# Value mixing of a decoder step on eight cores: all eight heads in one sweep, x turned by fp32r matmuls with a unit matrix

## The chip, the cores and the metric

One program runs on the 8 cores of one Trainium2 chip; each core computes 64 of the 512 prompt tokens and one sample. Times are device microseconds of the slowest core, the median of several runs. Core 3 is the slowest in the profile, and its page and rows are shown where no other core is named. PE is TensorE (PEld its weight loads), DVE VectorE, ACT ScalarE, POOL GpSimd, SP the engine that issues most DMAs.

## What is computed

One layer of a decoder with two mixers that share an input projection, cut to what matters here:

```
xn = rmsnorm(x, g_mix);  q, k, v, u = split(xn @ w_in)       # D = 2048, 8 heads of 128
a  = softmax(mask(rope(q) @ rope(k).T * scale))               # two maps per head
w  = a[0] - lam * a[1]                                        # 64 own tokens x 512 keys
o  = rmsnorm(w @ v, g_sub) * (1 - lam_init)
h  = x + concat([o, pool_mixer(u)]) @ w_out
h  = h + (silu(gate) * up) @ w_down          # gate, up = split(rmsnorm(h, g_ffn) @ w_gate_up)
h  = h + sigmoid(rmsnorm(h, g_ple) @ w_ple_gate) * (p @ w_ple_proj)
y  = rmsnorm(h, g_final);  k, v and the pooling state are outputs too
```

Every core needs the keys of all 512 tokens, and so computes them all. For the values it uses w @ (xn @ Wv) = (w @ xn) @ Wv: it first mixes the rows of x by the probabilities of a head (for its 64 tokens only) and then multiplies by that head's value weights.

## The kernel before, in words

All weights come in one stream of 198 chunks of 1 MB (128 x 2048 fp32), each read once, into numbered raw slots; slots become free late in the front and join the turn (FIRST_LOADS, LAST_LOADS). SP issues the stream strictly in order and waits for the slot of each chunk. For precision each chunk is split: ACT writes the high part in fp32r (high_half, L865), DVE the rest (low_part, L386), each in two halves, into 2 split slots, later 3 (SPLIT_SWITCH). A product is three matmuls: high x high, high x low, low x high. x, h, the probabilities and the mixed rows are split alike. Every engine has its order written out by hand; the loops call high_to(n) and low_to(n) where the parts up to chunk n are to be made. A semaphore wait holds all that is queued behind it on its engine.

The order of TensorE:

1. Chunks 0 and 1: two tiles of keys (L521), which need all of x. Then own queries (rows_chunk, L468 to L470: x or h stationary with 66 columns, the weights moving with 512), x_stats, key tiles 2 to 7 (tile, L486), own rows of u for the pooling, and the pooled half of the output projection ("wo", 8 chunks, key tile 7 in their middle). Between them go the scores (L590, L591: q3 is laid out so that in half 0 only rows 0 to 63 are not zero and in half 1 only rows 64 to 127), the turns of the probabilities (prob_turns, L613), and past_products on DVE, which multiplies the gathered pages of cached keys.
2. Values, 32 steps g (VP0 on, chunks 32 to 39). turn_rows(g), in the first 16 steps only: 8 fp32 transposes (L507) of 128x128 turn the high and low parts of 128 features of x back to rows of tokens; ACT (nat_high) and DVE (nat_low) copy them over x. mix_rows(g) (L649): 12 matmuls, the turned x stationary, moving the probabilities of four heads (256 columns). ACT and DVE split the result (mixed_part). project_values(g) (L669, L670): for each of four heads a weight tile of 128x128 stationary, moving both parts of the own and the mixed rows in one access pattern (264 columns), then the high parts under the low weights (132). Steps 0 to 15 are heads 0 to 3, steps 16 to 31 heads 4 to 7; so x is mixed twice. The sample's work on its cached values (weigh, join_pages, sample_values, L682) stands in the second sweep.
3. Output projection of o (chunks WA0 to WA0+7, banks WO_BANKS), with the norm of o (o_square, o_sums, o_sqrt, o_norm, o_scale, o_low; once per four heads) in front and inside, and then per quarter of h: h_add (L1553), h_square, h_turns (L507, products), h_scale (L1560), h_high, h_low. The first gate chunk needs the first quarter of h.
4. Gate/up (88 chunks), down (44), the gated input (18), all with 66 stationary columns and 512 moving; then the last norm and y.

Of the kernel before, what the change touches and what calls it, by code (L numbers as in the profile page):

```python
# [20 lines left out]
ALU = mybir.AluOpType  # L21
# [6 lines left out]
P = 128  # L28
NC = 8
D = 2048  # L30
KD = D // P
# [32 lines left out]
PIECES = KD // 4  # L64

# [10 lines left out]
        + [("key", 6)] + [("wo", i) for i in range(4)] + [("key", 7)] + [("wo", i) for i in range(4, 8)])  # L76
# [4 lines left out]
SWEEPS = 2  # L81
DT = SWEEPS * KD
# [33 lines left out]
NAT_READ = {11: 4, 12: 8, 13: 12, 3: 12, 4: 16, 5: 16, 6: 16}  # L116
# [28 lines left out]
SPLIT_SWITCH = WA0  # L145


def split_slot(c):

    return c % 2 if c < SPLIT_SWITCH else (2, 0, 1)[(c - SPLIT_SWITCH) % 3]  # L150
# [75 lines left out]
def layer(nc, x_t, x_rows, p_t, weights, w_pool, vectors, gain_final, const, rope, rope_own, mask, band,  # L226
          page_rows, state, cache_k, cache_v, y_out, k_out, v_out, u_out):
    with ExitStack() as ctx:
        def sb(name, shape, dt=F32, where=ctx):
# [3 lines left out]
                 "h_landed h_pooled dups_zeroed gfin_landed p_landed out_done y_stored u_stored "  # L233
# [6 lines left out]
                 "nat_turned nat_high nat_low xw_ready xw_high xw_low xw_used acc_copied acc_freed v_scaled v_sample v_weighed "  # L240
# [16 lines left out]
        with ExitStack() as front:  # L257
            xl = sb("x_low", [P, KD * T], F32R, where=front)
        wh_b = sb("w_high2", [P, CH], F32R)
        wl_b = sb("w_low2", [P, CH], F32R)  # L260
        raw_b = sb("raw_late", [P, 2 * CH])
# [3 lines left out]
        with ExitStack() as front:  # L265
# [4 lines left out]
        xo = sb("own_split", [P, 2, XO], F32R)  # L270
        keys = sb("keys", [P, 2 * XP])
        wide = sb("wide", [P, CH + 2 * T])
# [25 lines left out]
            + [keys[:, i * XP:(i + 1) * XP] for i in range(2)] + [wide[:, 0:CH], qbd[:, :]] \  # L298
            + [raw_h[:, i * CH:(i + 1) * CH] for i in range(3)] \
            + [qu[:, :], wt[:, :]]  # L300
        tabs = wide[:, CH:CH + 2 * T]
# [4 lines left out]
        ah = acts[:, 0:n_act].rearrange("p (k t) -> p k t", k=FF)  # L306
        al = acts[:, n_act:2 * n_act].rearrange("p (k t) -> p k t", k=FF)
# [10 lines left out]
        o_root = wide[:, CH:CH + NH * R]  # L318
# [4 lines left out]
        gfin = qbd[0:R, :]  # L323
# [84 lines left out]
        def mixed_sum(g):  # L408

            return ps[:, 6 + g % 2, 0:4 * OWN].rearrange("p (h n) -> p h n", h=4)  # L410
# [1388 lines left out]
```

## Time and profile before

| | us |
|---|---|
| median of 3 runs | 833.02 (832.72 to 835.5) |
| the profiled execution | 830.51 |
| its span, core 3, the slowest | 827.8 |
| spans of cores 0 to 7 | 819.0 to 827.8 |

From the page of the profile:

```profile
PE 776.1 (94%) x4005; PEld 539.9 (65%) x4005; DVE 615.8 (74%) x707; ACT 497.7 (60%) x601; POOL 22.2 (3%) x32
PE   4889999999899996879999999999999999999995
PEclk9898999999999997888988889888888898998988
DMA  8979534739622448977999999999999999999960
```

The first line is busy time, share of the span and instructions of each engine. Below, the span is cut into 40 slices of 20.7 us, and each digit is a share in tenths: of busy time, of the granted TensorE clock, of the DMA engines' busy time. Slices 1 to 11 are the part up to the values, 11 to 16 the two sweeps, 17 and 18 the output projection, the others the long stage of rows. A busy TensorE is not one at its peak: the ends of its matmuls are modelled, and a matmul is recorded longer than the distance to the next one's start.

### The profile page before, as it was taken

What the parts mean: (1) busy time and instruction counts of PE and PEld (TensorE: products, weight loads), DVE (VectorE), ACT (ScalarE), POOL (GpSimd) and SP (SyncE); (2) the same over time, 40 slices, a digit from 0 to 9 for tenths busy, and PEclk for the clock granted to TensorE, in tenths of its full rate; (3) what the DMA queues carried; (4) which work ended last, traced back from release to release, by engine and by line L of the source; (5) the groups of instructions that cost most, each with busy time, mean ns of one, the idle gap of its engine ahead of it and who ended that gap; (6) DMA issues with size and microseconds to landing.
All of it is one profiled execution on the core that took longest, in us unless ns stands there. A gap on an engine that the chain in (4) does not pass through costs nothing.

```text
span 827.8 us, 10479 instructions; the slowest of 8 cores (819.0 to 827.8 us)
## 1 busy us (share of the span) xinstructions
PE 776.1 (94%) x4005; PEld 539.9 (65%) x4005; DVE 615.8 (74%) x707; ACT 497.7 (60%) x601; POOL 22.2 (3%) x32
## 2 busy tenths in 40 slices
PE   4889999999899996879999999999999999999995
PEld 4867877777599996435555555555555555555553
DVE  3988587565665574678877888787888877978795
ACT  4865443444343442558776767776676776767874
POOL 1120000100000100000000000000000000000000
PEclk9898999999999997888988889888888898998988
DMA  8979534739622448977999999999999999999960
GB/s 255 318 222 299 185 124 150 225 122 315 214 96 103 150 163 271 287 260 247 339 347 341 338 337 346 344 341 331 340 346 340 340 339 343 338 338 336 340 221 26
DMA packets 35332, 221.79 MB, mean 268 GB/s; under 512 B 3790, under 2 KB 4060, under 8 KB 10448
## 3 DMA queue, kind: packets, MB, share of 16 engines
q1 hardware_dynamic: 33044, 212.79, 76.5%
q0 software_dynamic: 2240, 8.35, 3.5%
q8 instruction: 31, 0.51, 0.2%
q14 instruction: 17, 0.14, 0.1%
HBM read 219.65 MB, written 1.47 MB: 267 GB/s over the span
## 4 chain that ended last, share of the span: by engine, by line
PE 81%; DVE 12%; ACT 3%; DMA 2%; issue 1%; SPq 0%; ACTq 0%; DVEq 0%
PE banks L468 20%; PE banks L469 19%; PE banks L470 19%; PE banks L486 7%; DVE w_low L386 5%; PE banks L649 5%; PE banks L507 3%; PE banks L669 2%; PE banks L521 2%; DMA raw<-in_x_t 2%; ACT w_high L865 1%; PE banks L670 1%; PE banks L591 1%; PE banks L590 1%; PE banks L613 1%
## 5 line engine op out<-in xcount | busy, mean ns | idle before, releaser
L468 PE MATMUL banks<-w_high,activations 128*66 128x512 f32 x592 | 246.2, 416 | 0.0
L469 PE MATMUL banks<-w_low,activations 128*66 128x512 f32 x592 | 245.4, 415 | 0.0
L470 PE MATMUL banks<-w_high,activations 128*66 128x512 f32 x592 | 245.4, 415 | 0.0
L386 DVE TENSOR_TENSOR w_low<-raw,w_high 128x1024 fp32r<-128x1024 f32 x146 | 173.2, 1219 | 28.6 <-ACT w_high L865 27.7
L865 ACT ACTIVATE w_high<-raw 128x1024 fp32r<-128x1024 f32 x146 | 148.7, 1052 | 48.3 <-PE banks L470 15.6
L470 PEld LDWEIGHTS banks<-w_high,activations 128*66 128x66 f32 x592 | 86.7, 146 | 60.2 <-issue 0.6
L468 PEld LDWEIGHTS banks<-w_high,activations 128*66 128x66 f32 x592 | 86.7, 146 | 59.0 <-issue 1.3
L469 PEld LDWEIGHTS banks<-w_low,activations 128*66 128x66 f32 x592 | 86.9, 147 | 58.2 <-issue 0.4
L386 DVE TENSOR_TENSOR w_low<-raw_late,w_high 128x1024 fp32r<-128x1024 f32 x52 | 61.7, 1220 | 13.8 <-ACT w_high L865 13.8
L386 DVE TENSOR_TENSOR w_low<-raw_probs,w_high 128x1024 fp32r<-128x1024 f32 x52 | 61.4, 1219 | 9.9 <-ACT w_high L865 9.9
L386 DVE TENSOR_TENSOR w_low<-keys,w_high 128x1024 fp32r<-128x1024 f32 x48 | 56.1, 1218 | 5.4 <-ACT w_high L865 5.3
L865 ACT ACTIVATE w_high<-raw_late 128x1024 fp32r<-128x1024 f32 x52 | 53.4, 1053 | 9.2 <-PE banks L470 9.2
L865 ACT ACTIVATE w_high<-raw_probs 128x1024 fp32r<-128x1024 f32 x52 | 52.8, 1051 | 8.9 <-PE banks L470 8.9
L865 ACT ACTIVATE w_high<-keys 128x1024 fp32r<-128x1024 f32 x48 | 49.5, 1056 | 14.5 <-PE banks L470 14.5
L468 PE MATMUL banks<-w_high,own_split 128*66 128x512 f32 (+1 forms) x96 | 41.0, 427 | 12.6 <-DVE w_low L386 6.3
L386 DVE TENSOR_TENSOR w_low<-qu_rows,w_high 128x1024 fp32r<-128x1024 f32 x34 | 40.8, 1220 | 5.3 <-ACT w_high L865 5.1
L865 ACT ACTIVATE w_high<-qu_rows 128x1024 fp32r<-128x1024 f32 x34 | 35.2, 1054 | 15.2 <-PE banks L486 7.6
L1026 ACT ACTIVATE own_split<-banks 128x256 fp32r<-128x256 f32 x32 | 12.3, 386 | 52.8 <-PE banks L649 52.7
L486 PE MATMUL banks<-x_high,w_high 128*128 128x258 f32 x192 | 42.1, 301 | 1.0 <-DVE w_low L386 1.0
L386 DVE TENSOR_TENSOR w_low<-wide,w_high 128x1024 fp32r<-128x1024 f32 x32 | 38.3, 1221 | 6.4 <-ACT w_high L865 6.3
L470 PE MATMUL banks<-w_high,own_split 128*66 128x512 f32 (+1 forms) x96 | 39.6, 412 | 0.0
L469 PE MATMUL banks<-w_low,own_split 128*66 128x512 f32 (+1 forms) x96 | 39.5, 412 | 0.0
(238 smaller groups left out, 1162.0 us busy)
## 6 DMA issues: line engine op xcount, KB each, us to landing
raw<-in_weights SPq DMA_DIRECT2D x72, 1024.0 KB, 12.1
raw_late<-in_weights SPq DMA_DIRECT2D x26, 1024.0 KB, 14.9
raw_probs<-in_weights SPq DMA_DIRECT2D x26, 1024.0 KB, 15.5
keys<-in_weights SPq DMA_DIRECT2D x24, 1024.0 KB, 14.8
qu_rows<-in_weights SPq DMA_DIRECT2D x17, 1024.0 KB, 14.8
wide<-in_weights SPq DMA_DIRECT2D x16, 1024.0 KB, 13.5
queries<-in_weights SPq DMA_DIRECT2D x12, 1024.0 KB, 13.3
raw_x_high<-in_weights SPq DMA_DIRECT2D x3, 1024.0 KB, 11.3
```

What stands on the lines that cost most here:

```text
L386: eng.tensor_tensor(wls[s][:, q], raws[raw_slot(RAW_OF["w", c])][:, q], whs[s][:, q].bitcast(F32), ALU.subtract).then_inc(S["w_low"], 1)
L468: nc.tensor.matmul(out, hi, wh, start=first, stop=False)
L469: nc.tensor.matmul(out, hi, wl, start=False, stop=False)
L470: return nc.tensor.matmul(out, lo, wh, start=False, stop=last)
L486: ins = nc.tensor.matmul(ps[:, b + a, 0:HT], w, x[:, k, a * HT:(a + 1) * HT], start=k == 0 and w is wh and x is xh3, stop=k == KD - 1 and ...
L507: return nc.tensor.transpose(out, in_, ident[0:n, 0:n])
L521: ins = nc.tensor.matmul(ps[:, 2 * t + a, 0:HT], w, x[:, k, a * HT:(a + 1) * HT], start=k == 0 and w is wh and x is xh3, stop=k == KD - 1 ...
L590: nc.tensor.matmul(ps[:, bank, :], q3[:, a, i % 2, :], kt[:, a, 0:SEQ], start=True, stop=False)
L649: ins = nc.tensor.matmul(ps[:, 6 + g % 2, 0:4 * OWN], w[:, dt, at], x[:, 4 * s:4 * s + 4, n, :], start=n == 0 and w is xh3 and x is wt_h, ...
L669: nc.tensor.matmul(ps[:, i, 0:4 * R], whs[slot][:, at], both_moving(dt, g, i), start=dt == 0, stop=False)
L865: nc.scalar.activation(whs[split_slot(c)][:, q], raws[raw_slot(r)][:, q], ACT.Copy).then_inc(S["w_high"], 1)
L1026: nc.scalar.activation(mixed_part(g, 0), mixed_sum(g), ACT.Copy).then_inc(S["xw_high"], 1)
```

## The change

- scores is called once for each pair of key tiles and multiplies only the 64 rows of each half that aren't zero.
- The probabilities of all eight heads are ready before the first sweep. turn_rows uses plain matmuls in fp32r, x stationary and a unit matrix in fp32r moving. mix_rows moves 512 columns (eight heads), in 16 steps and not in 32. Of its result the heads 0 to 3 are split as before, the heads 4 to 7 (kept_part) over the part of x that is no longer needed.
- The second sweep has only project_values, from two tensors (own_moving, kept_moving), so with four matmuls per head in place of two.
- The sample's softmax, weigh, join_pages and sample_values move from the second to the first sweep; the norm of o for heads 0 to 3 goes beside the second sweep. sample_values moves 56 columns of ones and not 2.
- Order of x and w at the start, of x_stats, of key tile 7, of the low parts around them; a Sqrt with no use of its own loads ACT's table early.
- h_turns one chunk later, h_scale, h_high and h_low two steps later than h_add.
- Four more raw slots (RAW_ALL 20), slots 11 to 13 in use longer, other times for the first loads; the third split slot from VP0+5 on. The high and low parts of the activation lie by group (ahl).

The core of the diff:

```diff
-        + [("key", 6)] + [("wo", i) for i in range(4)] + [("key", 7)] + [("wo", i) for i in range(4, 8)])
+        + [("key", 6)] + [("wo", 0), ("wo", 1), ("key", 7)] + [("wo", i) for i in range(2, 8)])
-STREAM = [("x", 0), ("w", 0), ("x", 1), ("x", 2), ("w", 1), ("x", 3)] + [("w", c) for c in range(2, CHUNKS)]
+STREAM = [("x", 0), ("w", 0), ("x", 1), ("w", 1), ("x", 2), ("x", 3)] + [("w", c) for c in range(2, CHUNKS)]
-RAW_ALL = 16
-BEGIN_SLOTS = (0, 1, 2, 7, 14, 8, 15)
-FIRST_LOADS = {28: 9, 29: 14, VP0 + 5: 10, VP0 + 13: 11, VP0 + 15: 12, VP0 + 17: 13, VP0 + 18: 3, VP0 + 20: 4,
-               VP0 + 21: 5, VP0 + 22: 6, VP0 + 26: 7, VP0 + 27: 8}
-LAST_LOADS = {10: DN0 + 30, 11: GU0 + 6, 12: GU0 + 6, 13: GU0 + 6}
+RAW_ALL = 20
+BEGIN_SLOTS = (0, 1, 2, 14, 18, 19, 15)
+FIRST_LOADS = {28: 9, 29: 14, VP0 + 5: 10, VP0 + 8: 3, VP0 + 10: 7, VP0 + 11: 8, VP0 + 12: 4, VP0 + 15: 5, VP0 + 16: 6,
+               VP0 + 18: 11, VP0 + 20: 12, VP0 + 22: 13, VP0 + 34: 16, VP0 + 35: 17}
+LAST_LOADS = {10: DN0 + 30, 11: GU0 + 9, 12: GU0 + 33, 13: GU0 + 65}
-SPLIT_SWITCH = WA0
+SPLIT_SWITCH = VP0 + 5
...
                     if kind == "w" and c in FIRST_LOADS and slot in (7, 8):
-                        sync.wait_ge(S["osample_ready"], 1)
+                        sync.wait_ge(S["v_weighed"], 7)
...
-                    elif slot in NAT_READ:
-                        sync.wait_ge(S["xw_ready"], KD + NAT_READ[slot])
+                    elif slot in TURNED_READ:
+                        sync.wait_ge(S["xw_ready"], TURNED_READ[slot])
+                    elif slot in MIXED_READ:
+                        chunk_used(sync, MIXED_READ[slot])
...
-                    nc.tensor.matmul(ps[:, bank, :], q3[:, a, i % 2, :], kt[:, a, 0:SEQ], start=True, stop=False)
-                    nc.tensor.matmul(ps[:, bank, :], q3[:, a + 1, i % 2, :], kt[:, a + 1, 0:SEQ], start=False,
-                                     stop=True).then_inc(S["scores"], 1)
+                    for a in (2 * p, 2 * p + 1):
+                        for half in range(2):
+                            rows_ = slice(half * P // 2, (half + 1) * P // 2)
+                            ins = nc.tensor.matmul(ps[:, 6 + half, :], q3[rows_, a, half, :], kt[rows_, a, 0:SEQ],
+                                                   start=a == 2 * p, stop=a == 2 * p + 1)
+                            if a % 2:
+                                ins.then_inc(S["scores"], 1)
...
                         for n in range(4):
-                            ins = turn(ps[:, bank, n * P:(n + 1) * P], x[:, g, n * P:(n + 1) * P].bitcast(F32), P)
+                            ins = nc.tensor.matmul(ps[:, bank, n * P:(n + 1) * P], x[:, dt, n * P:(n + 1) * P], unit,
+                                                   start=True, stop=True)
...
                         for w, x in ((xh3, wt_h), (xh3, wt_l), (xl3, wt_h)):
-                            ins = nc.tensor.matmul(ps[:, 6 + g % 2, 0:4 * OWN], w[:, dt, at], x[:, 4 * s:4 * s + 4, n, :],
+                            ins = nc.tensor.matmul(ps[:, 6 + dt % 2, :], w[:, dt, at], x[:, :, n, :],
...
-                        nc.tensor.matmul(ps[:, i, 0:4 * R], whs[slot][:, at], both_moving(dt, g, i), start=dt == 0, stop=False)
-                        ins = nc.tensor.matmul(ps[:, i, 0:4 * R].rearrange("p (a l n) -> p a l n", a=2, l=2)[:, :, 0, :],
-                                               wls[slot][:, at], high_moving(dt, g, i), start=False, stop=dt == KD - 1)
+                        wh, wl = whs[slot][:, at], wls[slot][:, at]
+                        if g < KD:
+                            nc.tensor.matmul(ps[:, i, 0:4 * R], wh, both_moving(dt, i), start=dt == 0, stop=False)
+                            ins = nc.tensor.matmul(ps[:, i, 0:4 * R].rearrange("p (a l n) -> p a l n", a=2, l=2)[:, :, 0, :],
+                                                   wl, high_moving(dt, i), start=False, stop=dt == KD - 1)
+                        else:
+                            nc.tensor.matmul(ps[:, i, 0:2 * R], wh, own_moving(dt, 2), start=dt == 0, stop=False)
+                            nc.tensor.matmul(ps[:, i, 2 * R:4 * R], wh, kept_moving(dt, i, 2), start=False, stop=False)
+                            nc.tensor.matmul(ps[:, i, 0:R], wl, own_moving(dt, 1), start=False, stop=False)
+                            ins = nc.tensor.matmul(ps[:, i, 2 * R:3 * R], wl, kept_moving(dt, i, 1), start=False,
+                                                   stop=dt == KD - 1)
...
-                        if i == 1 and n:
-                            h_turns(n - 1)
+                        if i == 1 and n >= 2:
+                            h_turns(n - 2)
...
-                for n in range(4):
-                    low_to(WA0 + 6 + n)
-                    h_add(n, WO_BANKS[n], WA0 + 5 + n)
-                    h_scale(n)
-                    h_low(n)
-                low_to(GU0 + 3)
+                for t in range(7):
+                    if t >= 3:
+                        h_scale(t - 3)
+                    low_to(WA0 + 6 + t, 1)
+                    if t >= 3:
+                        h_low(t - 3)
+                    if 1 <= t < 5:
+                        h_add(t - 1, WO_BANKS[t - 1], WA0 + 4 + t)
+                    low_to(WA0 + 6 + t)
```

## Rows read from the trace of the kernel before

**Rows 1.** Stretches of core 3: start:end, length, busy of each engine, clock, DMA share, GB/s.
```profile
221.00:333.00 112.00, 100.05 (x829) 98.81 (x827) 63.45 (x106) 44.07 (x76) 4.79 (x5) 0.94 0.51 169
333.00:371.00 38.00, 30.95 (x128) 17.31 (x129) 26.75 (x34) 20.63 (x30) 0.80 (x1) 0.90 0.92 282
371.00:820.00 449.00, 447.24 (x1848) 265.23 (x1846) 370.92 (x348) 321.19 (x350) 0.57 (x1) 0.90 0.94 320
```
The engines stand in the order PE, PEld, DVE, ACT, POOL, each with its instructions.

**Rows 2.** Stretches of core 7, late in the long stage.
```profile
740.00:780.00 40.00, 35.73 (x154) 19.91 (x153) 31.21 (x31) 28.20 (x32) 0.00 (x0) 1.00 1.00 342
780.00:820.00 40.00, 31.50 (x134) 17.68 (x132) 32.56 (x37) 27.43 (x37) 0.00 (x0) 0.96 0.51 176
```

**Rows 3.** Waits of TensorE: line and releaser, us in total, times, longest.
```profile
PE banks L468 <- DVE own_split L1477: 6.1, 1, 6.1
PE banks L507 <- DVE products L1553: 5.5, 4, 2.1
PE banks L682 <- DVE keys L1454: 3.6, 1, 3.6
```

**Rows 4.** Timeline of TensorE: start, us, line, tiles, idle before and its releaser.
```profile
28.76 0.42 PE L521 MATMUL banks<-x_high,w_high 128*128 128x258 f32 x1 [2.39 <-DVE w_low L386]
...
206.48 0.45 PE L468 MATMUL banks<-w_high,own_split 128*66 128x512 f32 x1 [1.34 <-DVE w_low L386]
```

**Rows 5.** Stretches of core 3 that show the granted clock.
```profile
310.00:324.00 14.00, 10.38 (x53) 10.19 (x52) 6.02 (x7) 1.72 (x3) 0.00 (x0) 0.63 0.94 290
...
186.00:207.00 21.00, 19.66 (x137) 16.52 (x135) 11.84 (x14) 8.99 (x10) 0.73 (x1) 1.00 0.97 315
```

**Rows 6.** Chain that ended last: start, us, what; scores, turns of probabilities.
```profile
129.04 0.86 PE banks L590 x2
...
270.06 1.78 PE banks L613 x16
```

**Rows 7.** The same chain: a step of the first sweep, mixing in the second.
```profile
228.43 0.88 PE banks L507 x8
229.31 1.42 PE banks L649 x12
...
296.67 1.49 PE banks L649 x12
```

**Rows 8.** Timeline of TensorE in the first sweep, a pair of value matmuls.
```profile
246.78 0.34 PE L669 MATMUL banks<-own_split,w_high 128*128 128x264 f32 x1
246.96 0.23 PE L670 MATMUL banks<-own_split,w_low 128*128 128x132 f32 x1
247.03 0.34 PE L669 MATMUL banks<-own_split,w_high 128*128 128x264 f32 x1
```

**Rows 9.** Timeline of the weight loads there, fp32r and fp32.
```profile
247.07 0.19 PEld L670 LDWEIGHTS banks<-own_split,w_low 128*128 128x128 f32 x1
...
247.45 0.43 PEld L507 LDWEIGHTS banks<-const_sb,x_high 128*128 128x128 f32 x4
```

**Rows 10.** Chain that ended last: matmuls of 512 columns, early and late.
```profile
339.02 0.23 PE banks L469
...
508.31 0.26 PE banks L468
```

**Rows 11.** The same chain: the sample's values, 2 moving columns each.
```profile
314.56 3.57 PE banks L682 x16
```

**Rows 12.** The same chain around two turns of h.
```profile
359.67 0.48 PE banks L507 x4
...
363.18 1.22 DVE w_low L386
364.40 0.60 DVE products L1553
365.05 0.47 PE banks L507 x4
```

**Rows 13.** Waits of the queue of SP.
```profile
SPq L380 <- DVE w_low L386: 674.9, 180, 16.0
```

**Rows 14.** The last stretch of core 3.
```profile
780.00:820.00 40.00, 38.24 (x158) 22.18 (x156) 35.38 (x37) 29.27 (x36) 0.00 (x0) 0.93 0.48 168
```

More of the change, by code:

```diff
@@ L81 @@
 SWEEPS = 2
+SAMPLE_MIX = 4
+WO_OUT = (4, 3, 4, 3)
+SV = 56
 DT = SWEEPS * KD
@@ L269, in layer @@
         sb("pad2", [P, 2 * XP - 2 * CH])
-        xo = sb("own_split", [P, 2, XO], F32R)
-        keys = sb("keys", [P, 2 * XP])
-        wide = sb("wide", [P, CH + 2 * T])
+        with ExitStack() as front:
+            xo = sb("own_split", [P, 2, XO], F32R, where=front)
+            keys = sb("keys", [P, 2 * XP], where=front)
+            tabs_sb = sb("rope_tables", [P, 2 * T], where=front)
+        raw_d = sb("raw_own", [P, LEAD + 4 * CH])
+        wide = sb("wide", [P, CH])
         qbd = sb("queries", [P, CH])
@@ L317, in layer @@
         o3 = o_t.rearrange("p (h n) -> p h n", h=NH)
-        o_root = wide[:, CH:CH + NH * R]
+        o_root = [x[:, NH * R:NH * R + 4 * R] for x in (sbuf, tmp)]
         qb, prod = wt[:, 0:AW], wt[:, AW:2 * AW]
@@ L329, in layer @@
         scaled_t = rstd[:, 0:4 * R]
-        silu_t = [wide[0:R, CH + i * T:CH + i * T + Q4] for i in range(2)]
+        silu_t = [small_rows[0:R, 0:Q4], raw_d[0:R, 0:Q4]]
         act_t = [sbuf[0:R, i * T:i * T + Q4] for i in range(2)]
@@ L427, in _ @@
                     if kind == "w" and c in FIRST_LOADS and slot in (7, 8):
-                        sync.wait_ge(S["osample_ready"], 1)
+                        sync.wait_ge(S["v_weighed"], 7)
+                    elif slot in (16, 17) and before is None:
+                        chunk_used(sync, GU0 - 1)
                     elif kind == "w" and c in FIRST_LOADS and slot == 14:
@@ L680, in sample_values @@
                     pe.wait_ge(S["sample_paired"], 2)
+                    pe.wait_ge(S["nat_high"], KD)
                     for i in range(NH):
[L682 removed]
+                        nc.tensor.matmul(ps[:, 4, i * SV:(i + 1) * SV], val_pages[:, 0, i * P:(i + 1) * P], ones[:, 0:SV],
                                          start=True, stop=True)
[L684 removed]
+                    nc.tensor.matmul(ps[:, 4, NH * SV:NH * SV + 8], ones[0:4, :], ws_new, start=True, stop=True).then_inc(S["osample_ready"], 1)
                 def o_sums(s):
@@ L689, in o_sums @@
                         pe.wait_ge(S["o_rooted"], s)
-                    nc.tensor.matmul(ps[:, 5, 0:4 * R], ones, o_root[:, 4 * s * R:4 * (s + 1) * R], start=True,
+                    nc.tensor.matmul(ps[:, 5, 0:4 * R], ones, o_root[s], start=True,
                                      stop=True).then_inc(S["o_summed"], 1)
@@ L710, in _ @@
                 spread_sample()
-                tile(4, {4: lambda: scores(0), 5: lambda: scores(1)})
+                tile(4, {5: lambda: scores(0)})
                 for i in range(4):
@@ L718, in _ @@
                         prob_turns(i - 1)
-                tile(5, {4: lambda: scores(2), 5: lambda: scores(3)})
+                tile(5, {5: lambda: scores(1)})
                 for i in range(4):
@@ L1129, in act_high @@
                     act.wait_ge(S["act_turned"], j + 1)
-                    if j == 0:
-                        for slot in (11, 12, 13):
-                            low_wait(act, LAST_OF[slot], 1)
-                    nc.scalar.activation(ah[:, 4 * j:4 * j + 4, :], quads(4 + j % 2), ACT.Copy).then_inc(S["act_high"], 1)
+                    if j in ACT_SLOTS:
+                        low_wait(act, LAST_OF[ACT_SLOTS[j]], 1)
+                    nc.scalar.activation(ahl[:, j, 0], quads(4 + j % 2), ACT.Copy).then_inc(S["act_high"], 1)
                 for j in range(GROUPS):
```

396 lines of the change are left out of this document (207 added, 189 removed).

## The prediction

> **What bounds the kernel now.** I read the stretches of the slowest core, core 3, first [rows 1]. From 371 us to the end TensorE is busy 447 of 449 us at a mean granted clock of 0.90, and the DMA engines are 0.94 busy. So the last 450 us (gate/up, down, the gated input) are TensorE's on this core, with the stream of weights close behind. On core 7 late in this stage [rows 2] the clock is 1.00, TensorE is busy only 35.7 of 40 us and the DMA engines are full: there the stream is the bound. The change alters no matmul of this stage. What it can do is to start it earlier, and to bring the weights earlier by as much.
>
> The 371 us in front are where time can be won. The waits of TensorE [rows 3] name three holes: o's split (6.1), the turns of h that wait for the residual rows (5.5), the sample's pages (3.6). The timeline shows waits for low parts of weights, of which I give the first and a late one [rows 4]. Around a hole the granted clock falls towards the lower level (1.2 GHz): 310 to 324 us has 0.63 [rows 5].
>
> **Part one, up to the first turned rows (221 us before).** Four edits.
> 1. w 1 is fetched before x 2 and its low part comes before x_low(2); other low parts are made ahead of the reciprocals, and x_stats comes two chunks later. Gone are the wait of 2.39 us [rows 4], the slow matmuls behind it, and some of the smaller ones among the first q chunks. x_square and x_low still share the engines. I take -5, with -1 (only half of the first wait) and -8 as bounds.
> 2. scores: a call is 0.86 us [rows 6], 16 calls 13.8, and half of its 128 rows are zeros. After, each runs on its 64 rows, and the two halves of the array write two banks. Side by side they take half, -6.9; one after the other, 0. TensorE has no wait there, and mask and page products behind it start as much earlier. No row shows two matmuls side by side; I take -6.9, as nothing ties the halves together, and keep 0 as the bound.
> 3. Key tile 7 goes between the second and third output chunk, turns and masks are spread over the rest. At the end of this part there are three waits like the 1.34 us of [rows 4]. I take -3, bounds 0 and -4.
> 4. Moved in from the sweeps: the turns of heads 6 and 7 (1.78 us [rows 6]) and 20 narrow matmuls (the past's turns, the new scores) at 0.06 to 0.12 each, so 1.2 to 2.4; I take 1.2: +3.
> Sum -12 (-5 + 3 - 6.9 - 3 = -11.9).
>
> **Part two, the two sweeps (221 to 333 us, 112 before).** A step of the first sweep is 8 transposes (0.88 us), 12 mixing matmuls of 256 columns (1.42) [rows 7] and 8 value matmuls (0.9, by pairs of 0.24 [rows 8]): 3.2. A step of the second has 1.49 [rows 7] and 0.9: 2.4. Sixteen of each are 89.6; the other 22 us are holes and the lower clock.
> What counts is not the recorded length of a matmul but the distance of starts. In [rows 8] the 264-column matmul starts at 246.78 and 247.03, 0.25 apart, and the 132-column one between them lets the next start 0.07 later. Moving columns alone would make the pair 0.12 + 0.06. What fills it is the loading of weights: in this stretch the loads are 98.8 us busy for 827 of them [rows 1], 0.12 each, 0.88 of the time. So a narrow fp32r matmul with 128 stationary columns costs 0.12 here. Four transposes are 0.44 [rows 7], 0.11 each.
> After: a turn in fp32r loads 128 columns to move 128. Eight at 0.12 are 0.96 instead of 0.88: against its purpose the new turn saves nothing, it costs 16 x 0.08 = 1.3 us. Mixing all eight heads: 12 matmuls of 512 columns at 0.23 [rows 10] are 2.8 instead of 1.42 + 1.49. Values of the first sweep: 8 x 0.12 = 0.96. A step is 4.72, sixteen 75.5. In the second sweep the mixed rows lie in another tensor than the others, so each head has four matmuls (132, 132, 66, 66 columns) where there were two: 16 a step at 0.12 are 1.92, sixteen 30.7. The pure work grows from 89.6 to 106.2, by 16.6. Bounds of the 256 narrow ones in the second sweep: moving columns alone (0.06 and 0.03) give 11.5 us, the recorded 0.23 [rows 8] gives 59.
> A load of fp32r is recorded with 0.19 us, four of fp32 together with 0.43 [rows 9]: fp32r is not the faster to load. The Trainium skill ("TensorE: Matmul & The Clock Gate", Weight-path perf modes) says that a load of 128 weights which aren't fp32 is made fast by the compiler. By that page the second sweep would be near its lower bound of 11.5 us, and the kernel 19 us faster than I say.
> What goes: the hole of 3.6 [rows 3] before the sample's values, since their pages are weighed in the first sweep (DVE is busy 63 of these 112 us [rows 1]) and their gather no longer waits for it; their 16 matmuls at 3.57 [rows 11], 1.9 without the lower clock; the hole of 6.1, since o of the first four heads is normed while the second sweep runs; and the slow matmuls behind both. What is added: sample turns 0.4, the sample values' 1.9, first latencies 1. Sum 106.2 + 3.3 = 109.5: -3. The holes are mostly paid back in narrow matmuls.
>
> **Part three, the output projection and h (333 to 371).** Nine chunks take 38 us, where 9 x 12 x 0.23 and 1 for turns are 26. The last four come 5.38 us apart (359.67, 365.05 [rows 12]), a circle over DVE, PE and ACT. After, the turn of h runs a chunk later and its split two steps later, between halves of weights. I walked DVE's order with 1.22 us a half chunk and 0.6 an addition [rows 12], and 0.4 for scaling or splitting (my estimate): the ninth chunk can begin 28 us after the sweeps, DVE then coming last. 1.5 more for a lower clock: 29.5, -8. Bounds -3 and -11.
>
> **Behind it.** The raw slots in steady turn grow from 12 to 14. SP's queue waited 675 us for slots [rows 13], so more slots are more lead. What it is moved past (the weighed pages for slots 7 and 8, the turned rows for 3 to 6) is fulfilled by the end of the first sweep. The DMA engines are busy only 0.51 of the sweeps [rows 1], so there is time to fetch. I cost this at nothing. Its cover is the lead at the end: core 3's DMA is done at 780 + 0.48 x 40 = 799 us [rows 14], 29 us before the span's end.
> Sum -12 - 3 - 8 = -23. The profiled run took 830.5 us (span 827.8, 2.7 around it), 2.5 less than the median of 833.0. So 807.5 as that run, 810 as a median.
>
> **Rivals.**
> A. The second sweep falls to the lower clock: chance 0.12. It loads weights all the time and moves few columns, for 30 us on end. Nothing before is like it for that long, and the 3.6 us of 2-column matmuls [rows 11] stand in the stretch with 0.63 [rows 5]. At 1.2 GHz a load takes 0.22 (3.57 / 16 [rows 11]): 256 x 0.10 = 25.6 us more. Then 836, slower than before. It decides from 0.21 us a matmul on. Against it: a load every 0.12 us is steady work, and the first sweep's transposes kept the clock.
> B. The reduced clock of the last stage comes to the front, 0.10. There starts are also seen 0.26 apart instead of 0.23 [rows 10]. The 192 wide matmuls of the sweep would take 6 us more, the projection 1: 817. Against it: 186 to 207 us is dense, with the DMA engines at 0.97, and keeps 1.00 [rows 5]. The Trainium skill (same page, the part on the clock gate) knows a peak-current limiter that sets 13/16 of the clock once three cores of a die run dense matmuls; the 0.26 agrees with it, the 1.00 of that stretch doesn't.
> C. The scores don't run side by side, 0.10: 810 + 7 = 817.
> D. The stream doesn't come earlier, 0.08: a slot's wait holds SP's queue. DMA ends at 800 us as now (core 7: 780 + 0.51 x 40 [rows 2]), and a core that waits for it ends some 20 us later (core 7: 23): 820 in span, 825 as a median.
>
> **Chances.** My forecast, 800 to 820: 0.60. The range of 797 (all holes gone, narrow matmuls at 0.10) to 826 takes in B, C, D; A is left out. A measurement can't tell 0.3% from no change here. Faster 0.86, same 0.03, slower 0.11.
>
> **What would show it.** First turned rows near 209 us; a step of the first sweep 4.7 us and of the second 1.9; narrow starts 0.12 apart; granted clock 1.00 in both sweeps; no wait where the output projection begins; the ninth chunk at 348. I would be wrong first by the second sweep's clock, then by the pairs of scores, then if SP's queue shows a long wait for the weighed pages.

## The result and the profile after

The changed kernel takes 840.86 us (median of 6 runs, 837.55 to 842.97), the kernel before 832.87 beside it (831.82 to 835.5). The ratio is 1.009, with a 95% interval of 1.0064 to 1.0117: 0.9% slower, a small difference that is clear of the noise. I had predicted 810.0. Some executions of any of these kernels fall into a slower state, in which the cores of one die show a lower clock than the others (one of low132's four took 888 us); the medians below are over all executions, the ratios over the others.

The stretches of core 3 of the changed kernel (its profiled execution took 840.2, its span is 838.5), cut where its stages begin. The columns are those of [rows 1]:

```profile
12.00:225.00 213.00, 194.68 (x1242) 157.77 (x1243) 151.00 (x218) 104.13 (x139) 20.80 (x22) 0.97 0.69 215
225.00:301.00 76.00, 74.78 (x449) 65.47 (x449) 41.86 (x74) 27.60 (x58) 0.00 (x0) 1.00 0.48 161
304.00:358.00 54.00, 54.00 (x256) 53.79 (x256) 14.00 (x16) 10.50 (x12) 0.63 (x1) 0.51 0.72 217
358.00:391.00 33.00, 30.00 (x120) 17.35 (x120) 27.72 (x36) 21.90 (x30) 0.80 (x1) 0.88 0.68 209
391.00:640.00 249.00, 249.00 (x1114) 148.22 (x1113) 218.54 (x208) 191.65 (x206) 0.00 (x0) 1.00 0.99 331
640.00:760.00 120.00, 109.97 (x477) 63.07 (x476) 92.02 (x85) 77.43 (x85) 0.57 (x1) 1.00 1.00 333
760.00:820.00 60.00, 54.83 (x236) 30.98 (x235) 50.17 (x51) 44.35 (x52) 0.00 (x0) 1.00 0.95 325
```

The third line is the second sweep. TensorE is busy without a break, and its granted clock is 0.51: the lower level, 1.2 GHz. All eight cores show it between 305 and 345 us (0.50 to 0.53). The two sweeps of the kernel before have nothing like it: they had holes and some slow matmuls around them [rows 1, 3, 5]. The last three lines answer to 371:820 of [rows 1]: the clock is 1.00 now, not 0.90, but TensorE is no longer always busy and the DMA engines are, up to 760 + 0.95 x 60 = 817 us. In the kernel before they were done at 799 [rows 14].

By the points that the prediction named, in us from the start of core 3's span (the forecast's later points are added up from its first, 209):

| | before | forecast | after |
|---|---|---|---|
| first turned rows | 220.8 | 209 | 224.6 |
| output projection begins | 333.3 | 318.5 | 357.9 |
| nine chunks of it and of gate/up done | 370.7 | 348 | 391.2 |
| end of span | 827.8 | 805 | 838.5 |

So part one gave +3.9 (forecast -12), part two 133.2 us in place of 112.5, +20.7 (forecast -3), part three 33.4 in place of 37.4, -4.0 (forecast -8), and what is behind it -9.8 (forecast 0). The sum is +10.8; the spans differ by 10.7.

The waits of TensorE, in the columns of [rows 3]:

```profile
PE banks L499 <- DVE w_low L396: 28.7, 25, 3.1
PE banks L552 <- DVE w_low L396: 12.4, 1, 12.4
PE banks L517 <- DVE w_low L396: 3.8, 1, 3.8
PE banks L499 <- issue: 2.4, 1, 2.4
PE banks L538 <- DVE products L1608: 2.0, 1, 2.0
```

The holes of 6.1 and 3.6 us [rows 3] are gone, as forecast. New is the first line: 25 waits for low parts of row chunks. Four of them, 7.8 us, stand among the first q chunks; most of the others, about half of the time, in the last stage, where a split waits for its weights to land.

### The profile page after: what moved, and what is told of

It reads as the page before. It is cut to its first block, busy times and chain, and to the rows that moved or that the text cites. A ratio compares the mean times of both kernels' runs of the same rounds, so it can differ in the third digit from the quotient of the medians.

```text
span 838.5 us, 10300 instructions; the slowest of 8 cores (824.3 to 838.5 us)
## 1 busy us (share of the span) xinstructions
PE 778.3 (93%) x3941; PEld 543.9 (65%) x3941; DVE 610.6 (73%) x706; ACT 493.0 (59%) x603; POOL 25.9 (3%) x32
## 4 chain that ended last, share of the span: by engine, by line
PE 61%; DMA 25%; DVE 8%; ACT 3%; issue 2%; SPq 1%; ACTq 0%; DVEq 0%
DMA raw_own<-in_weights 12%; PE banks L499 12%; PE banks L500 12%; PE banks L501 12%; PE banks L517 8%; PE banks L683 5%; DVE w_low L396 5%; DMA wide<-in_weights 4%; DMA raw_late<-in_weights 4%; DMA products<-in_weights 3%; PE banks L711 2%; ACT w_high L911 2%; PE banks L714 2%; PE banks L712 2%; PE banks L667 2%
## 5 line engine op out<-in xcount | busy, mean ns | idle before, releaser
L499 PE MATMUL banks<-w_high,activations 128*66 128x512 f32 x592 | 235.2, 397 | 16.5 <-DVE w_low L396 14.0
L500 PE MATMUL banks<-w_low,activations 128*66 128x512 f32 x592 | 233.2, 394 | 0.0
L501 PE MATMUL banks<-w_high,activations 128*66 128x512 f32 x592 | 233.1, 394 | 0.0
L396 DVE TENSOR_TENSOR w_low<-raw,w_high 128x1024 fp32r<-128x1024 f32 x130 | 153.1, 1219 | 34.8 <-ACT w_high L911 34.0
L911 ACT ACTIVATE w_high<-raw 128x1024 fp32r<-128x1024 f32 x130 | 131.9, 1052 | 49.4 <-PE banks L517 23.7
L499 PEld LDWEIGHTS banks<-w_high,activations 128*66 128x66 f32 x592 | 80.9, 137 | 78.6 <-DVE w_low L396 13.6
L501 PEld LDWEIGHTS banks<-w_high,activations 128*66 128x66 f32 x592 | 81.0, 137 | 56.6 <-issue 0.6
L396 DVE TENSOR_TENSOR w_low<-raw_own,w_high 128x1024 fp32r<-128x1024 f32 x84 | 98.3, 1219 | 19.6 <-ACT w_high L911 19.5
L911 ACT ACTIVATE w_high<-raw_own 128x1024 fp32r<-128x1024 f32 x84 | 85.4, 1053 | 21.1 <-DMA raw_own<-in_weights 13.3
L396 DVE TENSOR_TENSOR w_low<-raw_probs,w_high 128x1024 fp32r<-128x1024 f32 x44 | 51.6, 1219 | 9.5 <-ACT w_high L911 9.5
L517 PE MATMUL banks<-x_low,w_high 128*128 128x258 f32 x192 | 39.4, 287 | 0.0
L517 PE MATMUL banks<-x_high,w_low 128*128 128x258 f32 x192 | 39.3, 286 | 0.0
```

The lines of the kernel that those rows point to most:

```text
L396: eng.tensor_tensor(wls[s][:, q], raws[raw_slot(RAW_OF["w", c])][:, q], whs[s][:, q].bitcast(F32), ALU.subtract).then_inc(S["w_low"], 1)
L499: nc.tensor.matmul(out, hi, wh, start=first, stop=False)
L500: nc.tensor.matmul(out, hi, wl, start=False, stop=False)
L501: return nc.tensor.matmul(out, lo, wh, start=False, stop=last)
L517: ins = nc.tensor.matmul(ps[:, b + a, 0:HT], w, x[:, k, a * HT:(a + 1) * HT], start=k == 0 and w is wh and x is xh3, stop=k == KD - 1 and ...
L911: nc.scalar.activation(whs[split_slot(c)][:, q], raws[raw_slot(r)][:, q], ACT.Copy).then_inc(S["w_high"], 1)
```

## Where the second sweep's clock went: pad, low132, pair

The experiments ran in three groups, each with the kernel before beside them: pad, low132, pair and start_old (before: 833.88 us), low_start, low_slots, low_fp32 and low_scores (834.81), both on one chip, and low_xstats, low_start_fp32, low_start_short and before_again on another (826.21). Times of different chips are not compared as they are.

The timeline of the changed kernel's second sweep, first at its start and then in its middle. One head is L711 to L714; the 16 x 4 heads begin 0.46, 0.45, 0.54 and from then on 0.85 us apart:

```profile
303.47 0.33 PE L711 MATMUL banks<-own_split,w_high 128*128 128x132 f32 x1
303.63 0.27 PE L712 MATMUL banks<-x_high,w_high 128*128 128x132 f32 x1
303.74 0.24 PE L713 MATMUL banks<-own_split,w_low 128*128 128x66 f32 x1
303.82 0.28 PE L714 MATMUL banks<-x_high,w_low 128*128 128x66 f32 x1
303.93 0.31 PE L711 MATMUL banks<-own_split,w_high 128*128 128x132 f32 x1
...
329.69 0.46 PE L711 MATMUL banks<-own_split,w_high 128*128 128x132 f32 x1
329.95 0.42 PE L712 MATMUL banks<-x_high,w_high 128*128 128x132 f32 x1
330.16 0.36 PE L713 MATMUL banks<-own_split,w_low 128*128 128x66 f32 x1
330.33 0.40 PE L714 MATMUL banks<-x_high,w_low 128*128 128x66 f32 x1
330.55 0.46 PE L711 MATMUL banks<-own_split,w_high 128*128 128x132 f32 x1
```

The first two heads run at my price, 0.11 us a matmul; in the third the clock falls under a TensorE that is busy all the time, and from then on a matmul costs 0.21. Rival A priced this at 25.6 us. The question is what takes the clock away. Three kernels give the same sweep more columns per weight load, or fewer loads.

pad lets the low weights meet as many columns as the high ones and adds a further group to the kept heads (132 and 264 columns by turns). The added columns go to parts of the banks that nothing reads, or are the product of low with low. The diff has its arguments shortened to `...`:

```diff
-nc.tensor.matmul(ps[:, i, 0:2 * R], wh, own_moving(dt, 2), ...)          # 132, 132, 66, 66 columns
-nc.tensor.matmul(ps[:, i, 2 * R:4 * R], wh, kept_moving(dt, i, 2), ...)
-nc.tensor.matmul(ps[:, i, 0:R], wl, own_moving(dt, 1), ...)
-ins = nc.tensor.matmul(ps[:, i, 2 * R:3 * R], wl, kept_moving(dt, i, 1), ...)
+for w in (wh, wl):                                                        # 132, 264, 132, 264
+    nc.tensor.matmul(bank[:, 0], w, own_moving(dt, 2), ...)
+    ins = nc.tensor.matmul(bank[:, 1:3], w, kept, ...)
```

> In the second sweep the four matmuls of a head move 132, 264, 132 and 264 columns instead of 132, 132, 66 and 66; the further columns repeat the kept rows into columns of the bank that nobody reads, and the low weights also meet the low parts (a term that the reference has and the kernel leaves out). Number of matmuls and of weight loads as in the changed kernel. Theory (the narrow sweep lets the granted clock fall): the sweep keeps the clock at 1.00, its matmuls start 0.12 us apart, it takes 32 us instead of 54, and the kernel 815 to 822 us instead of 841. Rival (the sweep is slow by its number of weight loads or by its access patterns, the clock follows): the sweep stays at 54 us or more, 841 or more.

Measured: 817.41 us (816.14 to 819.28; before beside it 833.88), with a clock of 1.00 from 300 to 360. The theory holds: the number of loads is the same, and the sweep isn't slow by it.

low132 widens only the two low matmuls, 66 to 132 columns:

```diff
-nc.tensor.matmul(ps[:, i, 0:R], wl, own_moving(dt, 1), start=False, stop=False)
+nc.tensor.matmul(ps[:, i, 0:2 * R], wl, own_moving(dt, 2), start=False, stop=False)
-ins = nc.tensor.matmul(ps[:, i, 2 * R:3 * R], wl, kept_moving(dt, i, 1), start=False,
+ins = nc.tensor.matmul(ps[:, i, 2 * R:4 * R], wl, kept_moving(dt, i, 2), start=False,
```

> Only the two low matmuls of a head are widened, from 66 to 132 columns, so 132 on average instead of 99. The columns that move are few still. Theory: if the clock goes by how much is moved, this is a step of the dose; 0.12 us apart and 32 us if it is enough, 54 us if not. I expect it not to be enough for the whole sweep: 835 to 841 us. Rival: no effect of width at all, 841.

Measured: 815.81 us, ratio to the kernel before 0.9784 (0.9755 to 0.9814). I had thought it not enough; it is. Its middle of the sweep, and its windows cut as above (core 7):

```profile
320.06 0.28 PE L711 MATMUL banks<-own_split,w_high 128*128 128x132 f32 x1
320.17 0.28 PE L712 MATMUL banks<-x_high,w_high 128*128 128x132 f32 x1
320.28 0.28 PE L713 MATMUL banks<-own_split,w_low 128*128 128x132 f32 x1
320.39 0.27 PE L714 MATMUL banks<-x_high,w_low 128*128 128x132 f32 x1
320.51 0.27 PE L711 MATMUL banks<-own_split,w_high 128*128 128x132 f32 x1
```

```profile
12.00:230.00 218.00, 207.45 (x1237) 168.54 (x1237) 151.15 (x217) 105.02 (x140) 20.80 (x22) 0.85 0.63 211
230.00:306.00 76.00, 74.88 (x448) 65.46 (x446) 42.05 (x74) 27.23 (x59) 0.00 (x0) 1.00 0.48 164
309.00:338.30 29.30, 29.30 (x261) 29.21 (x260) 14.69 (x18) 11.20 (x13) 0.81 (x1) 1.00 0.90 268
370.00:640.00 270.00, 270.00 (x1207) 160.63 (x1206) 237.14 (x223) 207.94 (x223) 0.00 (x0) 1.00 1.00 341
640.00:760.00 120.00, 109.50 (x478) 63.19 (x477) 92.28 (x87) 78.16 (x88) 0.57 (x1) 1.00 1.00 336
760.00:820.00 60.00, 40.80 (x173) 23.00 (x171) 40.72 (x46) 36.18 (x46) 0.00 (x0) 0.93 0.55 192
```

The same loads and the same order, a third more columns moved, and the sweep is over in 29 us, not 54. A head takes 0.45 us with 528 columns, and took 0.46 with 396 in the changed kernel before the clock fell: at the full clock the added columns cost nothing. The time is 25 us below the changed kernel's, which was measured at another time and had a higher clock in front (0.97 against 0.85 in the first lines of the two tables). A pair without these differences follows with low_start. What is shown is that wider low matmuls keep the clock; whether it goes by all columns together or by the 66-column matmuls alone, no run tells apart.

pair goes the other way: two matmuls a head as in the first sweep.

```diff
-                        if g < KD:
+                        if g < DT:
                             nc.tensor.matmul(ps[:, i, 0:4 * R], wh, both_moving(dt, i), start=dt == 0, stop=False)
```

> The second sweep multiplies with two matmuls per head again (264 and 132 columns) and takes heads 4 to 7 from the mixed rows that the first sweep left in the other tensor, so their values are those of wrong rows: this leaves the right mixed rows of heads 4 to 7 out. Half as many weight loads as the changed kernel, the same widths as before. Theory: clock 1.00, 8 matmuls a step at 0.12 us, sweep 16 us instead of 54, and the kernel near 803 to 812 us unless the weights come too late. Rival (number of loads is not what costs, the stream of weights is): no more than 5 us better than the padded one.

Measured: 815.81 us, the same as low132, though its sweep has half the loads. Its clock is 1.00 as well, with the 396 columns of the changed kernel on two loads instead of four. The rival of the expectation holds for the time (1.6 us less than pad). From the first turned rows to the projection pair takes 94.7 us and low132 107.9, but what it gives there it doesn't keep: from 600 to 760 us TensorE was busy 144.3 us in pair, 149.5 in low132, 152.8 in pad. This was the first sign that the stream of weights had become the bound.

The lower clock holds up the stream too. The slots 11 to 13 wait for chunks that the second sweep reads (MIXED_READ), and the queue of SP is strictly in order. Its waits, of the changed kernel and then of low132:

```profile
SPq L487 <- PE banks L714: 34.9, 3, 13.4
```

```profile
SPq L487 <- PE banks L714: 14.1, 3, 5.9
```

The DMA engines are done at 817 us in the one and at 760 + 0.55 x 60 = 793 in the other. Both cores end some 20 us later (838.5, 812.6). So the late sweep finds no lead in the stream that could make up for it; that it costs more than its own 25 us, these runs don't show.

## The start: start_old, low_start, low_xstats

start_old is the changed kernel with the order of its start as before:

```diff
-STREAM = [("x", 0), ("w", 0), ("x", 1), ("w", 1), ("x", 2), ("x", 3)] + ...
+STREAM = [("x", 0), ("w", 0), ("x", 1), ("x", 2), ("w", 1), ("x", 3)] + ...
-BEGIN_SLOTS = (0, 1, 2, 14, 18, 19, 15)
+BEGIN_SLOTS = (0, 1, 2, 18, 14, 19, 15)
-                    if i == 2:
+                    if i == 0:
                         x_stats()
```

and with the fetch of the constants and the high and low parts around it in their old places, without the early Sqrt.

> The changed kernel with the start of the kernel before: order of x and w in the stream, x_stats behind the first q chunk, squares and low parts in the old order. Theory (the new order of the start loses more in the q chunks than it wins before them, first turned rows at 224.6 us instead of 220.8): key tile 2 begins at 57.5 instead of 60.2 us, first turned rows at 216 to 220, kernel 834 to 838. Rival (the front's start is hidden behind the later wait for weights): the rows come earlier, the end doesn't, 841.

Measured: 832.12 us (830.44 to 832.29), 8.7 less than the changed kernel and below the range of theory one, with the second sweep still at the lower clock. The changed kernel was measured at another time, but the kernels before beside the two differ by only 1.0 (832.87, 833.88). So the edit that I had priced at -5 costs time. Cores with 0.95 to 0.98 of the clock between 60 and 160 us agree: first turned rows at 214.7 to 217.8 us in start_old, at 219.5 to 225.5 in the changed kernel. low_start has this edit and low132's:

> The changed kernel with low132's edit (the low matmuls of the second sweep take 132 columns) and with start_old's (order of fetches and splits at the start as before). Theory one, the front carries through: undoing the start gave 9 us in start_old and gives them here too, so 806 to 809 us, faster than low132 (815.8), with first turned rows near 219 us instead of 224. Theory two, the stream of weights binds behind the sweeps: what the front gives is spent waiting for weights at the end; then 813 to 817, with TensorE busy under 150 of the 160 us from 600 to 760 (149.5 in low132).

Measured: 809.76 us (807.36 to 810.1; before beside it 834.81), 6 less than low132 and just above theory one's range; first turned rows at 223.9 us and not 230.5. The front carries through. The other theory's reason, that the stream binds behind the sweeps, is true as well: TensorE is busy 150.9 of the 160 us from 600 to 760. But a front that is earlier brings the slots, and so the stream, earlier by as much (done at 786 us, not 793).

start_old and low_start differ only by low132's edit, ran on one chip, and their slowest cores (0 and 1) have the same clock of 0.81 in front. In the second sweep:

```profile
305.00:345.00 40.00, 40.00 (x187) 39.79 (x187) 11.99 (x11) 10.40 (x12) 0.00 (x0) 0.50 0.72 202
```

```profile
305.00:330.00 25.00, 25.00 (x224) 24.93 (x224) 12.21 (x14) 10.40 (x12) 0.00 (x0) 1.00 0.99 274
```

Both enter the sweep within 0.5 us of each other (302.3, 302.8); the projection begins at 355.7 and at 331.8, and the time is 832.12 and 809.76. So the width of two matmuls a head is worth 22.4 us of time and 23.8 in the trace, where rival A's sum said 25.6.

Where the changed kernel loses it, in the timeline of TensorE among the first q chunks; in brackets the idle time ahead and its releaser:

```profile
46.24 0.45 PE L499 MATMUL banks<-w_high,x_high 128*66 128x512 f32 x1 [1.89 <-DVE w_low L396]
50.28 0.45 PE L499 MATMUL banks<-w_high,x_high 128*66 128x512 f32 x1 [2.44 <-DVE w_low L396]
55.97 0.69 PE L499 MATMUL banks<-w_high,x_high 128*66 128x512 f32 x1 [3.13 <-DVE w_low L396]
```

In front of the q chunks the edit did what I had forecast. The keys of chunks 0 and 1 have no wait of 2.39 us any more, and q begins at 38.10 us where it began at 42.66:

```profile
42.66 0.40 PE L468 MATMUL banks<-w_high,x_high 128*66 128x512 f32 x1
```

```profile
38.10 0.39 PE L499 MATMUL banks<-w_high,x_high 128*66 128x512 f32 x1
```

Those 4.6 us and 2.7 more were lost until key tile 2 (57.5 before, 60.2 after). low_xstats takes low132 and puts back x_stats alone (the last three lines of the diff).

> low132 with one edit of the start undone: the sums for the root of x stand after the first chunk of q again, not after the third. In the changed kernel TensorE had holes among the first q chunks while ScalarE waited 7.3 us for these sums and the high parts of the next weights stood behind that wait. Theory one, this edit made the holes: most of the 6 us between low132 and low_start comes back, 809 to 812 us, first turned rows near 225 us (low132 230.5). Theory two, the order of fetches and low parts made them: 814 to 817, first turned rows after 228.

Measured: 814.89 us (811.0 to 827.4), first turned rows at 227.1 on core 3. The time can't tell: it is too spread, and low132 wasn't run on this chip. The trace of one core can't either, as the cores differ. By all cores whose clock in front goes the same way (0.80 or 0.81 from 60 to 160 us, 0.92 or 0.93 up to 220), the first turned rows come at 227.6 to 230.8 us in low132 (six cores), at 227.1 to 230.4 in low_xstats (four), and at 222.7 to 224.3 in low_start (four). So the place of x_stats has little of the 6.5 us, and theory two is the nearer one. Which of the other moves (fetches, low parts, squares, Sqrt) has the most stays open.

## The scores: low_scores

```diff
-                            rows_ = slice(half * P // 2, (half + 1) * P // 2)
+                            rows_ = slice(0, P)
```

> low132 with the scores over all 128 rows again (half of them zeros), in the new order of the calls. The side by side records gave 0.48 us a call instead of 0.86: undone, the 16 calls last 6 us longer, first turned rows 4 to 6 us later than in low132. In time: theory one, the front carries through, 819 to 822; theory two, the stream binds behind the sweeps, 815 to 818.

Measured: 818.49 us (2 runs, 817.2 to 819.8), 2.7 more than low132, at the edges of both theories. The timeline of low132, at its first two score matmuls (window 110.1:110.2) and at the whole first group (four calls of the kernel before), and then of low_scores at the same group:

```profile
110.19 0.82 PE L622 MATMUL banks<-keys,queries 64*128 64x512 f32 x2
```

```profile
110.19 2.39 PE L622 MATMUL banks<-keys,queries 64*128 64x512 f32 x8
```

```profile
109.36 4.37 PE L622 MATMUL banks<-keys,queries 128*128 128x512 f32 x8
```

Eight matmuls of 64 rows take 2.4 us, of 128 rows 4.4 (both at a clock of 0.81). Two of 64 rows are done in 0.82 us, where each by itself is recorded with 0.81, and the next two start at 110.83: the halves do run side by side. The starts of the last group differ by 2.2 us and the first turned rows by 2.4 (230.5, 232.9), though low_scores had been 1.7 ahead at key tile 2 (61.15 and 62.89). So 16 calls give some 4 us of my 6.9.

## The unit matrix: low_fp32, low_start_fp32

```diff
-ins = nc.tensor.matmul(ps[:, bank, n * P:(n + 1) * P], x[:, dt, n * P:(n + 1) * P], unit, start=True, stop=True)
+ins = turn(ps[:, bank, n * P:(n + 1) * P], x[:, dt, n * P:(n + 1) * P].bitcast(F32), P)
```

> low132 with the turns of x to rows of tokens as fp32 transposes again, still all eight heads in one sweep. By my sum the turn with a unit matrix costs 8 x 0.12 = 0.96 us a step and the transposes 0.88: sixteen steps get 1.3 us shorter, the time 0 to 2 us less (814 to 816). Rival, the purpose of the change: the unit matmul is cheaper; then the transposes make a step longer by over 0.1 us, and the sweep by over 1.6 us. To be read from the distances of the steps in the first sweep.

Measured: 816.44 us (2 runs, 815.6 to 817.3), not to be told from 815.81. The trace can tell: the mixing matmuls of two steps, in low_fp32,

```profile
246.15 0.48 PE L682 MATMUL banks<-prob_high_sb,x_high 128*128 128x512 f32 x1
...
250.72 0.48 PE L682 MATMUL banks<-prob_high_sb,x_high 128*128 128x512 f32 x1
```

are 4.57 us apart; in low132 they are 4.64 (246.28, 250.92). Twelve steps take 55.9 us in low_fp32 (241.56 to 297.48) and 56.5 in low132 (241.66 to 298.20). The turn that the change is named after costs 0.05 us a step more than the one it replaces, 0.8 us in all; I had said 0.08.

> low_start with fp32 transposes in the sweep: all that the runs so far favour put together. low_fp32's steps were 4.57 us against 4.63, so 16 x 0.05 = 0.8 us: 807 to 810 us. If the difference of the two kinds of turn doesn't add up with the better start, 809 to 811, the same as low_start.

Measured: 807.44 us; the kernel before took 826.2 beside it (821.5 to 831.2), and the ratio is 0.976 (0.9694 to 0.9825). It has the lowest time of the complete kernels here, but low_start ran on the other chip, where the kernel before took 8.6 us more; against the kernel before beside it low_start has the larger gain (25.1 against 18.8 us). No measurement tells the 0.8 us.

## What binds behind the sweeps: low_slots, low_start_short, before_again

low_slots takes the two added raw slots away (`VP0 + 34: 16, VP0 + 35: 17` out of FIRST_LOADS).

> low132 without the two added raw slots 16 and 17: 12 slots in steady turn as before the change. Theory one, the stream binds and its lead comes from the slots: the DMA engines stand idle sooner, the stream ends later than low132's 791 us, and the kernel takes 820 us or more (low132 815.8). Theory two, as my prediction costed it: the slots are worth nothing, 814 to 818.

Measured: 815.09 us (814.4 to 818.7), the same as low132. The slots are worth nothing, as I had costed them.

low_start_short fetches less and leaves out the last eighth of each weight chunk from the 21st of gate/up on:

```diff
+                        if c >= GU0 + 20:
+                            dst, src = dst[:, 0:CH * 7 // 8], src[:, 0:CH * 7 // 8]
                         sync.dma_start(dst, src).then_inc(raw_landed[slot], 16)
```

> low_start, but each weight chunk from the 21st of gate/up on is fetched with seven eighths of its columns only (the last eighth keeps what the slot held). All work of the engines stays. Theory one, the stream of weights binds in the last stage: TensorE's idle time of 9 us in 600 to 760 and 6 us behind it goes, and the time falls to 794 to 800. Theory two, TensorE is what sets the end: 806 to 810 as before.

Measured: 794.45 us. The window 640:760 of low_start (core 1), then of low_start_short (core 7):

```profile
640.00:760.00 120.00, 110.92 (x478) 63.79 (x476) 93.30 (x89) 81.02 (x90) 0.57 (x1) 0.99 1.00 337
```

```profile
640.00:760.00 120.00, 119.59 (x529) 70.59 (x528) 104.60 (x101) 93.24 (x102) 0.57 (x1) 1.00 0.89 291
```

TensorE's idle 9 us are gone. The time is 13 us below low_start_fp32's 807.44 of the same group of runs, which has all of low_start and 0.8 us less in the turns. In the last stage the stream is the bound.

before_again is the kernel before, unchanged, profiled on the chip of the last group.

> The kernel before the change, unchanged, for a profile beside those of the experiments. low132, low_start and the others show a granted clock of about 0.8 from 60 to 160 us and 1.00 in the last stage, where the kernel before had 0.95 and 0.89. Theory one, this goes with the chip: the kernel before shows 0.8 in front here too, and its last stage keeps 1.00 on this core. Theory two, it goes with the kernel: the last stage of the kernel before has 0.89 to 0.92 here as well and the front 0.95; time 832 to 835 either way.

Measured: 834.57 us. Its windows on core 3 and on core 4:

```profile
60.00:160.00 100.00, 98.40 (x556) 79.33 (x555) 68.98 (x103) 40.95 (x54) 2.06 (x3) 0.81 0.56 177
400.00:640.00 240.00, 239.88 (x1072) 142.66 (x1071) 208.66 (x194) 179.14 (x192) 0.00 (x0) 1.00 1.00 340
640.00:760.00 120.00, 109.18 (x467) 61.58 (x466) 92.61 (x86) 78.65 (x85) 0.57 (x1) 1.00 1.00 339
```

```profile
60.00:160.00 100.00, 94.47 (x586) 75.00 (x586) 72.62 (x106) 44.75 (x58) 2.62 (x4) 0.98 0.56 188
400.00:640.00 240.00, 239.91 (x1069) 142.28 (x1068) 207.05 (x191) 178.72 (x191) 0.00 (x0) 1.00 1.00 341
```

Theory one holds on core 3: a reduced clock of 0.81 lies in the front here, and the last stage has 1.00 where the first profile had 0.90 [rows 1]. Core 4 has it in neither place and ends at 818.0, core 3 at 828.9; their first turned rows are at 220.9 and 229.7. So the reduced clock comes and goes with the run and the core, in one and the same kernel. Where it lies in the front it costs 9 us there, and then the stream sets the end. It also gives a pair for the whole change with the two faults mended, on two chips: from core 3 here to low_start's core 1, both with 0.81 in front, the first turned rows come 5.8 us earlier (229.7, 223.9), the output projection 10.3 (342.1, 331.8), the end of the nine chunks 17.0 (379.7, 362.7), the end of the span 23.3 (828.9, 805.6). Why the last stage adds another 6 us to what the front gives isn't settled; the two added slots don't do it.

## Why the prediction was wrong, by its steps

The step that failed is the price of the second sweep in part two: 256 narrow matmuls at 0.12 us. At the full clock the price is right (0.11; from the first turned rows to the projection low132 takes 107.9 us, forecast 109.5). But with the widths of the change the sweep doesn't keep that clock, and at the lower level a matmul costs 0.21, the point from which rival A decides by my own words. I gave it a chance of 0.12 and left it out of the range, on the ground that a load every 0.12 us is steady work. Busy with loads was not enough: low132 has the same loads and keeps the clock, and the pair start_old and low_start puts the difference at 22.4 us. The transposes of the first sweep, which I named as a witness, stood between mixing matmuls of 256 columns [rows 7]; the second sweep has nothing wide between. The sum for A, 836 us, is near the 840.9 measured partly by luck: the front came out 16 us worse than its -12, and the part behind the ninth chunk 10 us better than its 0.

Then by size:
- The start, -5: it is +6.5 in the trace with the reduced clock and 8.7 in the time (start_old). The wait at 28.8 us [rows 4] went, and q began 4.6 us earlier. I didn't walk ACT's and DVE's order behind it: three holes of 1.9 to 3.1 us stand among the q chunks and take it back.
- The scores, -6.9: I took 0.43 us off each call. In low132 and low_scores four calls differ by 1.98 us in their records, 0.5 a call at a clock of 0.81; about 4 us reach the first turned rows. Rival C fell.
- Key tile 7 and the moved-in work, 0 together: about -1.8, an estimate (5.8 less the scores' 4).
- The turn, +1.3: +0.8. The first sweep's step of 4.72: 4.63. Sample turns, sample values and first latencies, 3.3 us: not read one by one, they are in the 107.9 us.
- Part three, 29.5 us for nine chunks: 33.4 in the changed kernel, whose projection begins at the lower clock; 31.6 in low132 and 30.9 in low_start. Two holes remain in low132: 0.6 us for a low part of the weights (at 348.4 us), and 2.4 us before the first gate chunk (at 365.4), for which the profile shows no releaser.
- Behind it, 0: -9.8. The kernel before lost time there to the reduced clock, which the changed one didn't meet; it became bound by the stream in exchange, 18 us later than before. The slots did nothing (low_slots). Rival D's rule, that a core which waits for the stream ends some 20 us after it, held for all: 838.5 behind 817, 812.6 behind 793, 805.6 behind 786. Each of my rivals stood alone; that a lower clock in the sweep would also make the stream late was in none of them.
- Rival B: the reduced clock did come to the front in the experiments, but in the kernel before as well, so it isn't the change's doing.

With the two faults mended the change gives 25 us (834.8 to 809.8), about the 23 that I forecast, but by luck. By the pair of before_again and low_start the front gives 5.8 us (forecast 12), the sweeps 4.5 (3), part three 6.7 (8), and what is behind it 6.3, which I had at nothing.

The Trainium skill ("TensorE: Matmul & The Clock Gate", Weight-path perf modes) has a load of 128 weights that aren't fp32 made fast. No run here shows it for fp32r: with 132 columns at the full clock, some 0.06 us of moving by the 0.23 of 512 columns [rows 10], starts stay 0.11 apart. The Trainium skill (same page, Part 3: Packing small matmuls) says that products with few rows in different groups of rows run at the same time. That the trace confirms, with 2.4 us for eight against 4.4.

## What to carry to other kernels

When an edit takes moving columns out of a stretch that lives on weight loads, price it at both levels of the clock: TensorE showed as busy all the time here and still fell to 1.2 GHz. Going from 66 to 132 columns was free in this sweep, where a load takes 0.11 us, so a wider matmul with a useless part can be the faster one. And an edit that closes one hole in a start where three engines take turns is worth what the walk of all three orders says, not the length of the hole: here 4.6 us were won ahead of the next stage and 7.2 lost in it.

## What was new about the hardware

- A sweep with TensorE busy without a break lost the full clock soon after it began (on core 3 heads 0.45 us apart up to 304.4, then 0.85) and ran at the lower level to its end at 357.9; all eight cores show 0.50 to 0.53 between 305 and 345 us, and so does start_old (0.50, one core 0.58). The same sweep with a third more columns moved kept 1.00, on both chips of the experiments.
- A narrow fp32r matmul with its own load of 128 x 128 starts every 0.11 us at the full clock, with 132 columns alone or with 66 and 132 mixed, and every 0.21 at the lower level (mixed).
- Two matmuls on 64 rows each, one on rows 0 to 63 and one on rows 64 to 127, into different banks, run side by side: two in 0.82 us (one alone is recorded with 0.70 to 0.81), eight in 2.39, where eight on 128 rows take 4.37.
- The same kernel shows the reduced clock of 0.81 in its front in one run and 0.90 in its last stage in another; within one run, some cores have neither (818.0 beside 828.9 us).
